# Transformer block with a mixture of experts: the last norm beside the last expert, residual tiles ahead, 13 copied weight units

**Profiler page.** How to read it: one execution, slowest core, us unless ns; L and a number is a source line. 1 busy time by engine, 2 the same in 40 slices (tenths; PEclk the granted TensorE clock), 3 DMA queues, 4 the chain that set the end, 5 groups by cost and what they waited for, 6 DMA issues and landing times.

```text
span 2315.7 us, 40587 instructions; the slowest of 8 cores (2257.3 to 2315.7 us)
## 1 busy us (share of the span) xinstructions
PE 1551.4 (67%) x15254; PEld 1133.0 (49%) x15377; DVE 862.8 (37%) x1848; ACT 644.9 (28%) x1298; POOL 466.6 (20%) x446
## 2 busy tenths in 40 slices
PE   1666867876777876567429668776666787666660
PEld 1322436765666766344327445554444555444440
DVE  2699655654554655423442111111111122111114
ACT  4568543432333333223112111111111111111113
POOL 1244023333233424201101111111111111111000
PEclk9987989999888897778659888888888988787785
DMA  8999997479999799799977999999999999999937
GB/s 191 114 105 117 104 106 79 54 88 106 110 108 109 93 111 104 126 184 231 200 131 117 202 200 203 220 227 221 220 221 205 196 206 221 223 220 220 213 90 259
DMA packets 135790, 373.51 MB, mean 161 GB/s; under 512 B 6832, under 2 KB 13872, under 8 KB 132016
## 3 DMA queue, kind: packets, MB, share of 16 engines
q0 software_dynamic: 118464, 322.09, 86.8%
q1 hardware_dynamic: 17136, 48.81, 6.9%
HBM read 541.96 MB, written 125.83 MB: 288 GB/s over the span
## 4 chain that ended last, share of the span: by engine, by line
PE 50%; another core or an unknown queue 14%; issue 11%; DVE 9%; DMA 8%; ACT 6%; POOL 2%; SPq 1%; DVEq 0%; ACTq 0%; POOLq 0%
PE ps L750 18%; PE ps L730 10%; DMA arena<-x 6%; PE ps L579 5%; DVE arena L1083 3%; PE ps L585 3%; PE ps L361 2%; PE ps L540 1%; PE ps L415 1%; DMA out<-arena 1%; PE ps L476 1%; PE ps L717 1%; DVE arena L1398 1%; DVE selb L1311 1%
## 5 line engine op out<-in xcount | busy, mean ns | idle before, releaser
L750 PE MATMUL ps<-arena 128*128 128x256 bf16 x4096 | 537.2, 290 | 275.3 <-DVE arena L1377 226.1
L750 PEld LDWEIGHTS ps<-arena 128*128 128x128 bf16 x4096 | 421.2, 104 | 392.2 <-issue 288.8
L1377 DVE TENSOR_TENSOR arena<-arena,ps 128x256 bf16<-128x256 f32 x256 | 107.6, 421 | 510.5 <-ACT arena L1029 510.5
L730 PE MATMUL ps<-arena 128*128 128x512 bf16 x929 | 243.9, 384 | 6.4 <-issue 1.7
L1029 ACT ACTIVATE arena<-ps 128x256 f32<-128x256 f32 x256 | 96.8, 385 | 500.3 <-PE ps L750 498.9
L579 PE MATMUL ps<-arena 64*64 64x128 f32 (+1 forms) x2560 | 166.9, 270 | 38.9 <-issue 25.0
L361 PE MATMUL ps<-arena 128*128 128x512 bf16 x498 | 136.4, 431 | 59.2 <-ACT arena L804 34.5
L579 PEld LDWEIGHTS ps<-arena 64*64 64x64 f32 x2560 | 135.2, 145 | 55.4 <-issue 51.0
L1390 DVE TENSOR_SCALAR arena<-ps,gate 128x512 f32<-128x512 f32 x32 | 22.6, 747 | 343.4 <-DMA h_rows<-arena,idx 339.7
L1083 DVE SCALAR_TENSOR_TENSOR arena<-arena,cw 128x2048 f32<-128x2048 f32 x48 | 135.9, 2832 | 9.4 <-ACT arena L806 4.8
L730 PEld LDWEIGHTS ps<-arena 128*128 128x128 bf16 x1024 | 101.9, 100 | 76.5 <-issue 4.5
(11 more groups left out here) (243 smaller groups left out, 2309.1 us busy)
## 6 DMA issues: line engine op xcount, KB each, us to landing
arena<-pre_gu POOLq DMA_DIRECT2D x14, 4096.0 KB
arena<-wg POOLq DMA_DIRECT2D x18, 2048.0 KB
arena<-wu POOLq DMA_DIRECT2D x18, 2048.0 KB
arena<-wd POOLq DMA_DIRECT2D x18, 2048.0 KB, 83.3
pre_gu<-wg POOLq DMA_DIRECT2D x14, 2048.0 KB, 28.0
pre_gu<-wu POOLq DMA_DIRECT2D x14, 2048.0 KB, 46.7
pre_dn<-wd POOLq DMA_DIRECT2D x14, 2048.0 KB, 62.6
arena<-pre_dn POOLq DMA_DIRECT2D x14, 2048.0 KB, 59.7
```

The costliest lines, as they stand in the source:

```text
L730: op = e.matmul(pf(jc * 2 + half), HTT[:, fc, jc * 128:(jc + 1) * 128], WDN[u % 3][:, fc % 8, half * 512:(half + 1) * 512], start=(fc == 0 ...
L750: op = e.matmul(pf(hb)[:, gu * 256:(gu + 1) * 256], WGU[u % 3][:, gu, dc, (fc % 8) * 128:(fc % 8 + 1) * 128], XG[e_ % 2][:, dc, :], start= ...
L1377: e.tensor_tensor(out=HTT[:, fc, :], in0=SGs[fc % 2][:, :], in1=pf(4 + fc % 2)[:, 256:512], op=ALU.mult).then_inc(S["e_ht"], 1)
```

**Old kernel.**

| | us |
|---|---|
| median of 3 runs | 2311.3 (2306.75 to 2316.69) |
| profiled execution, its own time | 2317.25 |
| span of its slowest core (core 4) | 2315.7 |
| spans of the other cores | 2257.3 to 2309.7 |
| granted TensorE clock, cores | 0.832 to 0.842 |

**Computes.**

```python
h = x + mixer(rmsnorm(x, norm_mix_w))          # gated delta rule both ways, pooling, out projection
xn = rmsnorm(h, norm_ffn_w)
probs = softmax(xn @ router_w)                 # 16 experts
gate, idx = top_k(probs.T, 256)                # each expert chooses 256 tokens
xg = xn[idx]
y = (silu(xg @ w_gate) * (xg @ w_up)) @ w_down * gate
h = h.at[idx].add(y)                           # for each of the 16 experts
out = rmsnorm(h, norm_final_w)
```

**Modification.**

1. Stage 3: x tiles go into eight buffers HX of their own (OFF_A + 32 K to 64 K), the first eight loaded ahead and then one after each h store; DVE adds from HX into HB; XB has four buffers instead of two.
2. The gate and up weights of unit 2, whose buffer holds HX now, are loaded after the last add of stage 3; the down weights of unit 2 after all stores of stage 3.
3. PRE is 3, 5, ... 27: 13 copies at the same 13 places; the copy at the start of stage 3 is gone. Unit 3 is read in bf16, units 29 and 31 in f32.
4. Last norm: h is loaded into 16 buffers HT as soon as expert 14's scatter has landed (tiles 8 to 15 also after unit 30's gate and up products). ACT squares tiles 0 to 7 between the gates of the last expert (blocks fc 10 to 13, two in each), tiles 8 and 9 before the last YS; DVE forms tiles 0 to 2 in blocks 14 and 15. The last expert's result is not added to h in DRAM: its 256 rows of h are gathered into HR, YS is added, they are normed as tiles 16 and 17, and written over those rows of out after the 16 plain stores have landed.

The diff, cut to its core:

```diff
--- before.py
+++ after.py
@@ -284,12 +284,15 @@
...
         HB = [view(OFF_F + i * 4 * K, [128, D], F32) for i in range(4)]
+        HX = [view(OFF_A + 32 * K + i * 4 * K, [128, D], F32) for i in range(8)]
+        HX_IN = [S["x_in%d" % i] for i in range(4)] + [S["fn_in%d" % i] for i in range(4)]
         NWBC2 = view(OFF_F + 16 * K, [128, D], F32)
-        XB = [view(OFF_F + 20 * K + i * 2 * K, [128, D], BF16) for i in range(2)]
+        XB = [view(o_, [128, D], BF16) for o_ in (OFF_F + 20 * K, OFF_F + 22 * K, OFF_D + 12 * K, OFF_D + 14 * K)]
         H_ST = [S["st_h%d" % i] for i in range(4)]
-        X_ST = [S["st_x%d" % i] for i in range(2)]
+        X_ST = [S["st_x0"], S["st_x1"], S["o_st1"], S["fn_nw"]]
...
@@ -316,10 +319,14 @@
-        HL = [view(OFF_A + i * 4 * K, [128, D], F32) for i in range(4)]
-        OTL = [view(OFF_A + 16 * K + i * 4 * K, [128, D], F32) for i in range(2)]
-        H_LD = [S["fn_in%d" % i] for i in range(4)]
-        OST = [S["o_st0"], S["o_st1"]]
+        HT = [view(o_ + i * 4 * K, [128, D], F32) for o_ in (OFF_A + 32 * K, OFF_C) for i in range(8)]
+        JUNKS = [view(OFF_D + 4 * K + i * 4 * K, [128, D], F32) for i in range(2)]
+        HR = view(OFF_E, [128, 2, D], F32)
...
@@ -1029,6 +1036,15 @@
+                    if e_ == E - 1 and 10 <= fc < 14:
+                        for tc in (2 * (fc - 10), 2 * (fc - 10) + 1):
+                            act_final_sq(e, tc)
+                    if e_ == E - 1 and fc == 13:
+                        act_final_rt(e, 0)
+                if e_ == E - 1:
+                    act_final_sq(e, 8)
+                    act_final_sq(e, 9)
...
+        def act_final_sq(e, tc):
+            n = tc + tc // 8
+            if tc < 16:
+                e.wait_ge(HT_IN[tc][0], HT_IN[tc][1] + 16)
+                if tc == 0:
+                    e.wait_ge(S["e_dn"], 240)
+                src = HT[tc][:, :]
+            else:
+                e.wait_ge(S["fn_v"], 10 + tc - 16)
+                src = HR[:, tc - 16, :]
+            if n > 0:
+                e.wait_ge(S["fn_act"], n)
+            e.activation(out=JUNKS[tc % 2][:, :], in_=src, func=AF.Square, accum_out=FSS[:, tc:tc + 1]).then_inc(S["fn_act"], 1)
...
+        def act_final_rt(e, part):
+            n = (8, 17, 20)[part]
+            cs = (slice(0, 8), slice(8, 16), slice(16, 18))[part]
+            e.wait_ge(S["fn_act"], n)
+            e.activation(out=FSR[:, cs], in_=FSS[:, cs], func=AF.Sqrt, bias=epsc[:, :], scale=1.0 / D).then_inc(S["fn_act"], 1)
...
         def act_final(e):
-            for tc in range(NTC):
-                e.wait_ge(H_LD[tc % 4], 16 * (tc // 4 + 1))
-                if tc >= 2:
-                    e.wait_ge(OST[tc % 2], 16 * (tc // 2))
...
-                e.activation(out=OTL[tc % 2][:, :], in_=HL[tc % 4][:, :], func=AF.Square, accum_out=small[:, 8:9]).then_inc(S["fn_act"], 1)
-                e.wait_ge(S["fn_act"], 2 * tc + 1)
-                e.activation(out=small[:, 9:10], in_=small[:, 8:9], func=AF.Sqrt, bias=epsc[:, :], scale=1.0 / D).then_inc(S["fn_act"], 1)
+            for tc in range(10, 16):
+                act_final_sq(e, tc)
+            act_final_rt(e, 1)
+            act_final_sq(e, 16)
+            act_final_sq(e, 17)
+            act_final_rt(e, 2)
...
@@ -1268,11 +1301,13 @@
                 if tc < NTC:
-                    e.wait_ge(XIN[tc % 4], 64 + 16 * (tc // 4 + 1))
+                    e.wait_ge(HX_IN[tc % 8], (64 if tc % 8 < 4 else 0) + 16 * (tc // 8 + 1))
+                    if tc >= 4:
+                        e.wait_ge(H_ST[tc % 4], 16 * (tc // 4))
...
                         e.wait_ge(S["op_mm"], 2 * tc + half + 1)
-                        e.tensor_tensor(out=HB[tc % 4][:, hs], in0=pf(2 * (tc % 2) + half), in1=HB[tc % 4][:, hs], op=ALU.add).then_inc(S["op_h"], 1)
+                        e.tensor_tensor(out=HB[tc % 4][:, hs], in0=pf(2 * (tc % 2) + half), in1=HX[tc % 8][:, hs], op=ALU.add).then_inc(S["op_h"], 1)
...
@@ -1383,19 +1418,45 @@
+                    if e_ == E - 1 and fc == 14:
+                        dve_final_rs(e, 0)
+                        dve_final_tile(e, 0)
+                    if e_ == E - 1 and fc == 15:
+                        dve_final_tile(e, 1)
+                        dve_final_tile(e, 2)
...
+        def dve_final_tile(e, tc):
+            if tc == 0:
+                e.wait_ge(S["fn_nw"], FNW0 + 16)
+            ht = HT[tc][:, :] if tc < 16 else HR[:, tc - 16, :]
+            e.scalar_tensor_tensor(out=ht, in0=ht, scalar=FRS[:, tc:tc + 1], in1=NWF[:, :], op0=ALU.mult, op1=ALU.mult).then_inc(S["fn_v"], 1)
...
         def dve_final(e):
-            for tc in range(NTC):
-                e.wait_ge(S["fn_act"], 2 * tc + 2)
-                e.reciprocal(out=small[:, 10:11], in_=small[:, 9:10]).then_inc(S["fn_v"], 1)
-                e.wait_ge(S["fn_v"], 2 * tc + 1)
-                e.scalar_tensor_tensor(out=OTL[tc % 2][:, :], in0=HL[tc % 4][:, :], scalar=small[:, 10:11], in1=NWF[:, :], op0=ALU.mult, op1=ALU.mult).then_inc(S["fn_v"], 1)
+            for tc in range(3, 8):
+                dve_final_tile(e, tc)
+            e.wait_ge(S["e_rows0"], 288)
+            e.wait_ge(S["e_ys"], 2 * E)
+            e.wait_ge(S["e_yd"], 2 * E)
+            for jc in range(2):
+                e.tensor_tensor(out=HR[:, jc, :], in0=HR[:, jc, :], in1=YS[:, jc, :], op=ALU.add).then_inc(S["fn_v"], 1)
+            dve_final_rs(e, 1)
+            for tc in range(8, 16):
+                dve_final_tile(e, tc)
+            dve_final_rs(e, 2)
+            for tc in (16, 17):
+                dve_final_tile(e, tc)
...
@@ -1580,13 +1641,12 @@
-            for u in (1, 2):
-                load_gu(e, u)
+            load_gu(e, 1)
             for tc in range(NTC):
                 e.wait_ge(S["n2_v"], tc + 1)
-                if tc >= 2:
-                    e.wait_ge(X_ST[tc % 2], 16 * (tc // 2))
-                e.tensor_copy(out=XB[tc % 2][:, :], in_=XN2Fs[tc % 2][:, :]).then_inc(S["n2_bf"], 1)
+                if tc >= 4:
+                    e.wait_ge(X_ST[tc % 4], 16 * (tc // 4))
+                e.tensor_copy(out=XB[tc % 4][:, :], in_=XN2Fs[tc % 2][:, :]).then_inc(S["n2_bf"], 1)
...
@@ -1606,16 +1666,20 @@
         def pool_moe(e):
+            e.wait_ge(S["op_h"], 32)
+            load_gu(e, 2)
...
             e.wait_ge(S["n2_bf"], 16)
-            for u in (0, 1, 2):
+            for u in (0, 1):
...
+            load_dn(e, 2)
...
@@ -1627,7 +1691,18 @@
-                pool_rows_out(e, e_)
+                if e_ + 1 < E:
+                    pool_rows_out(e, e_)
+            e.wait_ge(S["sc_rows"], 32 * (E - 1))
+            e.wait_ge(S["e_tr"], 2 * E)
+            for jc in range(2):
+                e.indirect_dma_start(out=HR[:, jc, :], out_offset=None, in_=h_d[:, :], in_offset=bass.IndirectOffsetOnAxis(ap=idx[:, E - 1, jc:jc + 1], axis=0)).then_inc(S["e_rows0"], 16)
+            e.wait_ge(S["fn_v"], 23)
+            e.wait_ge(S["o_st0"], 256)
+            for jc in range(2):
+                e.indirect_dma_start(out=out_d[:, :], out_offset=bass.IndirectOffsetOnAxis(ap=idx[:, E - 1, jc:jc + 1], axis=0), in_=HR[:, jc, :], in_offset=None).then_inc(S["sc_rows"], 16)
+            e.wait_ge(S["sc_rows"], 32 * E)
...
@@ -1652,39 +1727,37 @@
...
+            for d_ in range(2):
+                e.wait_ge(S["do_acc%d" % d_], 80)
+                e.wait_ge(S["ds_b%d" % d_], 16)
+                e.wait_ge(S["ds_o%d" % d_], 16)
+            for t1 in range(8):
+                e.dma_start(out=HX[t1][:, :], in_=x_d[t1 * 128:(t1 + 1) * 128, :]).then_inc(HX_IN[t1], 16)
+                if t1 == 0:
+                    e.dma_start(out=NWBC2[:, :], in_=nw_d[1]).then_inc(S["nw_in"], 16)
+            for tc in range(NTC + 1):
+                if tc < NTC:
                     e.wait_ge(S["op_h"], 2 * tc + 2)
                     e.dma_start(out=h_d[tc * 128:(tc + 1) * 128, :], in_=HB[tc % 4][:, :]).then_inc(H_ST[tc % 4], 16)
+                    t1 = tc + 8
+                    if t1 < NTC:
+                        e.dma_start(out=HX[t1 % 8][:, :], in_=x_d[t1 * 128:(t1 + 1) * 128, :]).then_inc(HX_IN[t1 % 8], 16)
                 if tc >= 1:
                     e.wait_ge(S["n2_bf"], tc)
-                    e.dma_start(out=xn_d[(tc - 1) * 128:tc * 128, :], in_=XB[(tc - 1) % 2][:, :]).then_inc(X_ST[(tc - 1) % 2], 16)
-            e.wait_ge(S["e_h"], 256)
-            e.wait_ge(S["e_dn"], 256)
+                    e.dma_start(out=xn_d[(tc - 1) * 128:tc * 128, :], in_=XB[(tc - 1) % 4][:, :]).then_inc(X_ST[(tc - 1) % 4], 16)
+            e.wait_ge(S["e_h"], 8 * (NU - 2))
+            e.wait_ge(S["e_dn"], 8 * (NU - 2))
             e.dma_start(out=NWF[:, :], in_=nw_d[2]).then_inc(S["fn_nw"], 16)
-            e.wait_ge(S["sc_rows"], 512)
-            for tc in range(-3, NTC):
-                t1 = tc + 3
-                if t1 < NTC:
-                    if t1 >= 4:
-                        e.wait_ge(S["fn_v"], 2 * (t1 - 4) + 2)
```

(19 more changed lines are left out.)

32 lines of the change are left out of this document (12 added, 20 removed).

**Outcome.** Run time went down by 2.8%.

The changed kernel takes 2243.0 us (median of 4 runs, 2236.7 to 2257.1); the kernel before took 2312.9 beside it. The ratio is 0.9715, 95% interval 0.9654 to 0.9776: 2.8% faster. I had forecast 2249 and a range of 2222 to 2292. The profiled execution took 2257.1. Its slowest core is now core 7, where it was core 4 before; since stage 3 begins up to 29 us apart from core to core in either execution, I set core 4 of after beside core 4 of before, whose rows stand ahead of the prediction. In two profiled executions (q0 filled, squares late) the cores of one die ran at a granted clock of 0.77, those of the other at 0.83 to 0.85, and of these two the table of experiments holds the other die's cores.

A forecast was written before the change was run, and what follows sets the result against it. The prediction took DMA transfers to bound the kernel nearly everywhere. Its terms, -54.8 - 20 + 22 + 31.5 - 40.5, gave -62: 2255 for the profiled execution, 2249 for the median, range 2222 to 2292.

The forecast's parts named there:

- stage 3: Stage 3: q0 empties at 1047, SP's queue moves the rest alone, last add near 1068; 54.8 us off.
- top-k, gathers: Between stage 3 and the experts: durations unchanged, gathers at 1144 and PE's first expert product at 1154.
- unit 3: Experts: unit 3 from a bf16 copy, first waiting YS at 1246 instead of 1321; some 20 us won.
- unit 29: Last of the 13 expert periods: unit 29 from f32 adds 22 us; expert 14's YS at 2141.
- unit 31 and squares: Last expert: h loads wait behind unit 31's f32 weights, ACT stands at its first square; 31.5 us added.
- tail: After PE's end: transfers of h and out, then the final scatter; 38.5 us instead of 79, 40.5 saved.
- cover of 4 us: Top-k: q0's weight stream ends near 1140, so gathers queued behind it at 1144 are hidden by 4 us.
- The 40: Experts: us for one f32 unit, 6.29 MB written, from down weights alone at 157 GB/s.
- transfers holding stage 3 as before: Rival, stage 3: 9.6 us a tile throughout, last add at 1111, time 2292; chance 0.14.
- The norm truly beside the expert: Rival, last expert: scatter lands before unit 31's weights, squares cost PE nothing, end 12 earlier at 2237; chance 0.10.
- The lower clock in stage 3: Rival, stage 3: PE at 1.2 GHz, 12.1 us a tile, last add at 1149, time 2330; chance 0.05.
- moved transfers would cancel the gain: Rival, whole kernel: transfers only move from stage 3 into the experts, DMA stays the bound, no change; chance 0.03.

The follow-up runs named there:

- q0 filled: Changed kernel with unread copies of unit 29 and of unit 31's gate and up added to POOL's queue q0 in stage 3: ratio 1.0065.
- squares late: Changed kernel with all squares, roots and products of the last norm behind the last expert's YS: ratio 0.9695.
- old buffers: Changed kernel with stage 3's x tiles loaded one ahead again and POOL's cast two bf16 buffers deep: ratio 0.9743.
- kept fourteenth copy: Changed kernel with the earlier kernel's fourteenth copy kept ahead of stage 3's weights and used; only unit 31 from f32: ratio 0.9825.
- swap of 3 and 31: Changed kernel with unit 31 copied instead of unit 3, still 13 copies: ratio 0.9723.
- nine: Changed kernel with nine copies, units 3 to 19; units 21, 23, 25 and 27 from f32: ratio 0.9703.

**Why the prediction came out, and which term missed.**

In the time of core 4, which went from 2315.7 to 2238.6 (it gained more than the median of the runs, 70 us, as its stage 3 also began earlier):

| term | forecast | measured on core 4 |
|---|---|---|
| ahead of stage 3 | 0 | -6.6 |
| stage 3 | -54.8 | -48.1 |
| top-k, gathers | 0 | +0.7 |
| unit 3 | -20 | -18.5 |
| unit 29 | +22 | +18.4 |
| unit 31 and squares | +31.5 | +23.3 |
| tail | -40.5 | -46.3 |
| sum | -62 | -77 |

By the medians of the table the terms are -3, -49, -1, -18, +18, +27 and -44, some -70 together. So the sum came within 8 us of this partly by luck: stage 3 gave 6 to 7 us less than I had, and the end (the last two lines) 9 to 14 more.

*Stage 3.* The first half of the mechanism was right: one packet for one until q0 runs dry at 1046 to 1048, and the run with q0 filled has it at 121 GB/s to the end of the stage. The second half was not. By 1046 SP's queue had moved 15.2 MB, counted from its first x loads, where I had 12.3; then it ran at 339 to 448 GB/s until 1054, not at 313; and from 1050 on the h stores lie 5.7 to 6.1 us apart and DVE's adds wait for PE. So the last tiles went at PE's pace, not at the queue's. The last store at 1068.09 also flatters the term: the first came 6.6 us earlier than before, which is the scatter between executions, so the stage itself gave 48, not 54.8. The h stores lay 4.5 to 6.1 us apart at first, as said, but then mostly 8 to 11 and at last 6 again, where I had 7 to 8 later. That the tiles ahead hide latency, not bytes, holds for the rate (121 GB/s with q0 full, with them or without) and for the 7 us of the old buffers; what I had left out is that they also move 1.6 MB ahead of the stage.

*Top-k.* Unchanged, as said. The cover of 4 us that I gave the gathers was too small: q0's last packet ahead of the gathers started at 1136, 8 us before them, and the kept fourteenth copy, some 62 us of q0, lengthened stage 3 by 21 and delayed the gathers by only 20.

*Unit 3.* 1248 against 1246. The swap of 3 and 31 prices it apart: 16 us ahead of YS 1, of which 3 come back in the periods, so 13 in all where I said 20.

*Unit 29.* 87.9 us against 89; 19 by the run that copies it, 22 forecast.

*Unit 31 and the squares: the term that missed.* The direction held: h loads follow unit 31's weights, ACT stands. But the weights landed 5 to 8 us earlier behind the YS than I had (gate and up 21.7 behind it instead of 27, down 32 instead of 40), so the last f32 unit was in after 32 us, and the scatter landed 36.9 us behind the YS, not 47. The 40 was 6.29 MB at 157 GB/s, which I read off as the rate of down weights alone; but of the 9.5 MB that q0 moved in that window only 6.3 are down weights. The third and last of those loads landed 9.9 us after the second, which is 212 GB/s, and unit 31's down weights landed 10.3 us after its gate and up, 204 GB/s. So I put the mean rate of a full queue on the last weights in it; why the last ones go faster is not shown. And ACT's stand, which I followed through PE's last blocks, is on no path to the end: both kernels with the squares elsewhere end as late. The step that set the end was the one I carried beside it for the stores: 54 us of transfers from the landing of the scatter.

*Tail.* 32.7 instead of 38.5. Some 2 us of this are the wrong landing, from which both PE's end and the transfers' end were summed (they came 9 and 11 earlier); 4 are the final scatter, which took 7.2 us from its issue at 2231.36 to the end at 2238.6, near the middle of the bounds 4 to 11 and not the upper one that I took.

The rivals: transfers holding stage 3 as before is refuted by its 105 us, and q0 filled shows how near it lay: with q0 full SP's rate is the one before, 121 GB/s, and only the bytes moved out of the stage shorten it, to 128 us. The norm truly beside the expert did not happen (ACT stood 10.9 us). The lower clock in stage 3 did not come; the granted clock rose from 0.78 to 0.88. That moved transfers would cancel the gain is refuted in sum, but true of single copies: nine, thirteen and thirteen with a swap take the same time.

The price of the Trainium skill ("DMA: Bandwidth & Descriptors", Anatomy of one DMA) had put the sum at 2240, which is nearer to 2243 than mine in a sum whose misses partly cancel, and for the last f32 unit it was the better figure, 31 us against the 32 after which the down weights had landed. Its 56 us for a period disagrees with the 67.0 measured; where q0 holds weights, gather and scatter in turn, the rows are the better guide.
